# Gate chunks of the attention steps cut in two, with transposes, values and small products between the parts

## The chip, the cores and the metric

The kernel runs on one core of one Trainium2 chip. The metric is the device time of one execution in microseconds (us); the median of three runs is taken. A core has a matrix engine (TensorE, PE in the profile, with its weight loads as PEld), a vector engine (VectorE, DVE), a scalar engine (ScalarE, ACT), a general engine (GpSimd, POOL) and a queue that issues transfers (SyncE, SP). Each engine works through its own list of instructions in the order in which the program wrote it; semaphores make one engine wait for another.

## The reference, cut to what matters

One inference step of a two-layer decoder trunk for a prompt of 256 tokens and 8 samples of one token each (264 tokens together, `NT`). Each layer runs two token mixers on the same input, sparse attention and gated linear attention (GLA), scales each by a sigmoid gate per channel and adds them:

```
z = x @ p['w_in']
q, kv6, nsa_g, gq, gk, gv, g_lr, g_r, mg = jnp.split(z, SPLIT_POINTS, axis=-1)
...
m_a, m_c = jnp.split(mg, 2, axis=-1)
y = (jax.nn.sigmoid(m_a) * a + jax.nn.sigmoid(m_c) * c) @ p['w_out']
```

`mg` has 2048 columns, that is 16 chunks of 128. Nothing in the attention needs them, and they need nothing of the attention: their products are the work that the kernel lays between the pieces of the attention.

## The kernel before, in words

All tiles are kept transposed, 128 channels on the partitions and 264 tokens along the row. Weights arrive as float32. To multiply faster, a weight tile is split into a high part (ACT copies it into a rounded type, `split_gate_hi`) and a low part (DVE subtracts the high part from the weight, `split_gate_lo`, line L1563). A product is then the sum of three: high by high, high by low, low by high. For one chunk of 128 output channels there are eight values of k (`KD`, the 1024 inputs in pieces of 128), so `split_chunk` issues 8 x 3 = 24 matmuls (lines L677, L678, L679) into one PSUM bank of the pair `acc`. `gate_chunk(e)` is such a chunk for the gates: e = 12 to 27 are the sixteen chunks of `mg`. It first waits for the low part of its weights (`gate_lo_d`; for e = 14 and 15 GpSimd makes it, `gate_lo_p`), then for its bank.

The attention of the prompt runs in nine steps, k = 0 to 8, of two units (heads) each. The order on every engine is written out by hand. On PE a step is:

- `scores(k)` (L850): queries by keys into the banks `sc`
- `prob_tr(2k-2)`, `prob_tr(2k-1)` (L617, tile PS): transposes of the probabilities of the step before into the banks `tb`
- the even gate chunk, e = 2k + 14
- `values(k-1)` (L874, L880): probabilities by values
- small products that differ by step: log decays and compressed transposes (k = 0; L933, L936, L617), sample transposes and decays (k = 1; L617, L901, L956, L959), GLA scores and sample values (k = 2; L966, L914, L917, L919), state updates (k = 3; L974, L1008), GLA values and decays (k = 4; L984, L994, L956), and so on
- the odd gate chunk, e = 2k + 15, for k < 6

DVE's list for a step is: `unit_max` of the two new units (L1731 to L1733), `prob_in` of the two old ones (L1757, copies the transposed probabilities out of `tb`), at k = 2 and 5 the GLA factors, `unit_prob` of the two new units (L1740 to L1743), then `split_gate_lo(2k + 15)` for k of 1 and more, then the evacuations of the small products, and last `split_gate_lo(2k + 16)`. So the low part of the odd chunk of a step is made in that step, and that of the even chunk of the next step at its end:

```
if k < 8:
    unit_prob(2 * k)
    unit_prob(2 * k + 1)
if 1 <= k and 2 * k + 15 < GATES:
    split_gate_lo(2 * k + 15)
```

ACT's list is: `unit_exp` of the two new units (each waits for `prob_tr` of the unit two before, since it writes over the same buffer PS), `gate_sigmoid` of the even chunk (L1206 empties its bank), `pair_out`, the scalar part of the small products, `split_gate_hi(2k + 16)`, `gate_sigmoid` of the odd chunk, `split_gate_hi(2k + 17)` (L1215).

Of the kernel before, what the change touches and what calls it, by code (L numbers as in the profile page):

```python
# [21 lines left out]
KD = D // 128  # L22
# [79 lines left out]
def build(nc, A, O):  # L102
# [18 lines left out]
    def slot_of(l, t):  # L121

        return (l * TILES + t) % RING

    def gate_tile(e):

        return T_GLA + e // 2 if e < 12 else T_MG + (e - 12) // 2

    def gate_name(e):

        return f"gla{e}" if e < 8 else f"gr{e - 8}" if e < 12 else f"mg{e - 12}"
# [14 lines left out]
    with ExitStack() as ctx:  # L146
# [34 lines left out]
        x_hi, x_lo = x_parts[:, 0], x_parts[:, 1]  # L181
# [3 lines left out]
        def gate_hi(e):  # L185

            if e < 22:
                a = (0 if e < 12 else 8 * NT) + 4 * NT * (e % 2)
                flat = mg_flat[:, a:a + 1024]
            else:  # L190
                flat = v1_flat[:, 1024 * (e % 2):1024 * (e % 2) + 1024]
            return flat.rearrange("p (k n) -> p k n", k=KD)
# [417 lines left out]
        def _(pe):  # L610
# [27 lines left out]
            for l in range(LAYERS):  # L638
                def wait(sem_, value):

                    pe.wait_ge(sem_, value)

                def take(bk, name):

                    wait(bk.done, bk.free(l, name))
                    return bk.bank(name)
# [24 lines left out]
                def split_chunk(name, w, n, hi, lo, k0=0, kn=KD, first=True, last=True):  # L671

                    bank = acc.bank(name)
                    if first:
                        wait(acc.done, acc.free(l, name))
                    for k in range(kn):
                        mm(bank[:, 0:NT], w[0](k0 + k, n), hi(k0 + k), start=(first and k == 0), stop=False)  # L677
                        mm(bank[:, 0:NT], w[0](k0 + k, n), lo(k0 + k), start=False, stop=False)  # L678
                        ins = mm(bank[:, 0:NT], w[1](k0 + k, n), hi(k0 + k), start=False, stop=(last and k == kn - 1))  # L679
                    if last:  # L680
                        ins.then_inc(acc.ready, 1)
                    return ins
# [11 lines left out]
                            if k == KD - 1:  # L694
                                ins.then_inc(acc.ready, 1)

                def gate_chunk(e):

                    name, n = gate_name(e), e % 2
                    hi, lo = gate_hi(e), wlo[slot_of(l, gate_tile(e))]  # L700
                    if e in (14, 15):
                        wait(gate_lo_p.sem, gate_lo_p.at(l, e - 13))
                    else:
                        wait(gate_lo_d.sem, gate_lo_d.at(l, e + 1 if e < 14 else e - 1))
                    split_chunk(name, ((lambda k, _: hi[:, k, :]), (lambda k, _: lo[:, k, 128 * n:128 * n + 128])), n,
                                lambda k: x_hi[:, k, :], lambda k: x_lo[:, k, :])

                split_pair(["q0", "q1"], split_in(T_Q), lambda k: x_hi[:, k, :], lambda k: x_lo[:, k, :],
                           lambda k: wait(x_lo_d.sem, x_lo_d.at(l, k + 1)))
# [22 lines left out]
                def rows_tr(i):  # L732
# [8 lines left out]
                    ins.then_inc(tb.ready, 1)  # L741

                gate_chunk(0)
                rotate(4)
                small_part(0)
# [98 lines left out]
                def scores(p):  # L844

                    t, c = p // 4, p % 4
                    bs = [take(sc, f"sc{2 * p + g}") for g in range(2)]
                    for br in range(2):
                        for g in range(2):
                            ins = mm(bs[g][:, 256 * br:256 * br + 128 * (t + 1)], qR[64 * g:64 * g + 64, c, 128 * t:128 * t + 128],  # L850
                                     kvT[64 * g:64 * g + 64, 2 + 2 * br, 0:128 * (t + 1)], start=True, stop=True)
                            if br == 1:
                                ins.then_inc(sc.ready, 1)

                def prob_tr(u):
                    t = u // 8
                    wait(u_prob.sem, u_prob.at(l, u + 1))
                    b = take(tb, f"pt{u}")
                    for br in range(2):
                        for kb in range(t + 1):  # L860
                            n = br * (t + 1) + kb
                            ins = tr(b[:, 128 * n:128 * n + 128], PS[:, u % 2, br, 128 * kb:128 * kb + 128], 0, 128)
                    ins.then_inc(tb.ready, 1)

                def values(p):

                    t, c = p // 4, p % 4
                    b = take(ob, f"o{p}")
                    wait(tb.done, tb.emptied(l, f"pt{2 * p + 1}"))
                    if p == 4:  # L870
                        wait(tb.done, tb.emptied(l, "pc11"))
                    o = [b[64 * g:64 * g + 64, 0:128] for g in range(2)]
                    for g in range(2):
                        mm(o[g], vc[:, 8, 64 * g:64 * g + 64], PTc[:, 4 * g + c, :], start=True, stop=False)  # L874
                    for br in range(2):
                        for kb in range(t + 1):
                            for g in range(2):
                                c0 = (3 + 2 * br) * 128 + 64 * g
                                end = br == 1 and kb == t
                                ins = mm(o[g], kvtok[:, kb, c0:c0 + 64], PT[:, g, br * (t + 1) + kb, :], start=False, stop=end)  # L880
                    ins.then_inc(ob.ready, 1)

                def compressed_tr(t):
                    wait(c_prob.sem, c_prob.at(l, t + 1))
                    for a in range(2):
                        b = take(tb, f"pc{t}{a}")
                        for i in range(4):
                            ins = tr(b[0:NWIN, 128 * i:128 * i + 128], CS[:, t, 4 * a + i, :], 0, 128)
                        ins.then_inc(tb.ready, 1)
# [39 lines left out]
                def log_decays():  # L929
                    b = take(tb, "la01")  # L930
                    wait(acc.done, acc.emptied(l, "small"))
                    for g in range(2):
                        ins = mm(b[:, 256 * g:256 * g + 256], small[0:RANK + 1, 128 * g:128 * g + 128], wa2[:, :], start=True, stop=True)  # L933
                    ins.then_inc(tb.ready, 1)
                    b = take(tb, "la2")
                    mm(b[0:NS, 0:256], small[0:RANK + 1, SEQ:NT], wa2[:, :], start=True, stop=True).then_inc(tb.ready, 1)  # L936
# [97 lines left out]
                for k in range(9):  # L1034
                    if k < 8:
                        scores(k)
                    if k >= 1:
                        prob_tr(2 * k - 2)
                        prob_tr(2 * k - 1)
                    if k == 5:  # L1040
                        compressed_tr(1)
                    if k < 8:
                        gate_chunk(2 * k + 14 if k < 7 else 27)
                    if 1 <= k < 8:
                        values(k - 1)
                    if k == 0:
                        log_decays()
                        compressed_tr(0)
                    elif k == 1:
                        sample_probs()  # L1050
                        sample_decays()
                        decays(0)
                    elif k == 2:
                        gla_scores(0)
                        sample_values()
                    elif k == 3:
                        sample_rows_tr()
                        gla_update(0, 0)
                        gla_update(0, 1)
                    elif k == 4:  # L1060
                        gla_values(0)
                        decays(1)
                    elif k == 5:
                        head_squares(0)
                        gla_scores(1)
                    elif k == 6:
                        gla_update(1, 0)
                    elif k == 7:
                        sample_output()
                        gla_values(1)  # L1070
                        gla_update(1, 1)
                        sample_output_tr()
                    elif k == 8:
                        head_squares(1)
                        values(7)
                    if k in updates_at:
                        sample_update(updates_at[k])
                    if k < 6:
                        gate_chunk(2 * k + 15)
                head_squares(2)  # L1080


# [990 lines left out]
```

## Time and profile before

| | us |
|---|---|
| three runs | 1053.91, 1055.88, 1056.93 |
| median | 1055.88 |
| profiled execution | 1057.43 |
| its span | 1055.7 |
| PE busy in the span | 948.2 |
| DVE busy | 672.9 |
| ACT busy | 498.6 |

A row of the timeline gives start, duration, engine, source line, operation, output and inputs with shapes, and the number of instructions merged in it; in brackets stands how long the engine sat idle before it, and who released it. Matmuls overlap in the pipeline, so the time that one costs is read from start to start, not from its duration. "PEclk" is the granted TensorE clock as a share of the full 2.4 GHz; 0.50 is 1.2 GHz.

### The profile page before, as it was taken

To read this page: it belongs to the slowest core of one execution; us is meant where nothing else is said; L and a number is where in the kernel's file an instruction comes from. 1 tells how busy PE (TensorE), PEld (TensorE's weight loads), DVE (VectorE), ACT (ScalarE), POOL (GpSimd) and SP (SyncE) were. 2 spreads that over 40 slices of the span, in tenths; PEclk is the share of its full clock that TensorE was granted. 3 is DMA by queue.
4 is the path that set the end of the run, shared out by engine and by line. 5 is a ranking of instruction groups with operands and counts; after the bars stand their busy time and mean duration, and the time that the engine had idled before them with its cause. 6 is when DMAs were issued, how large, how long until landed. Compare 5 with 4: busy or idle time off the path is not lost.

```text
span 1055.7 us, 18713 instructions
## 1 busy us (share of the span) xinstructions
PE 948.2 (90%) x7551; PEld 873.7 (83%) x7551; DVE 672.9 (64%) x1267; ACT 498.6 (47%) x982; POOL 136.2 (13%) x204
## 2 busy tenths in 40 slices
PE   2898998989897999999979889999889799999993
PEld 1887777877797999999978777887769799999992
DVE  5457668768677776544464766866867676754434
ACT  3432335554556666443453232555456665643432
POOL 5001721000103000001230153200010300000110
PEclk9999998989998999999989999999999899999997
DMA  9485952222343565555747594322235445655521
GB/s 245 117 212 167 217 194 80 82 80 56 110 160 120 163 197 169 191 176 184 186 120 214 158 236 166 108 68 73 75 90 173 142 141 179 194 168 198 166 76 41
DMA packets 159224, 155.55 MB, mean 147 GB/s; under 512 B 21282, under 2 KB 154754, under 8 KB 159074
## 3 DMA queue, kind: packets, MB, share of 16 engines
q1 hardware_dynamic: 155634, 142.44, 46.2%
q0 software_dynamic: 3504, 11.91, 3.7%
q8 instruction: 60, 0.98, 0.4%
q14 instruction: 26, 0.21, 0.1%
HBM read 149.27 MB, written 9.24 MB: 150 GB/s over the span
## 4 chain that ended last, share of the span: by engine, by line
PE 73%; DVE 15%; ACT 4%; issue 3%; SPq 3%; DMA 2%; POOL 0%; ACTq 0%; DVEq 0%
PE acc L677 18%; PE acc L678 18%; PE acc L679 18%; PE tr L617 3%; PE sc L805 3%; PE acc L654 2%; DVE wlo L1518 1%; DVE st L1732 1%; DVE wlo L1563 1%; SPq L450 1%; DMA PS<-in_cache_win_kv 1%; PE sc L850 1%; PE acc L691 1%; DVE PT L1757 1%; PE acc L693 1%
## 5 line engine op out<-in xcount | busy, mean ns | idle before, releaser
L1518 DVE TENSOR_TENSOR wlo<-wt,whi 128x1024 fp32r<-128x1024 f32 x176 | 212.4, 1244 | 111.0 <-ACT whi L1169 109.6
L1169 ACT ACTIVATE whi<-wt 128x1024 fp32r<-128x1024 f32 x176 | 176.7, 1048 | 96.0 <-PE acc L679 72.0
L677 PE MATMUL acc<-big_parts,whi 128*128 128x264 f32 x704 | 200.7, 285 | 1.1 <-DVE wlo L1518 0.7
L678 PE MATMUL acc<-big_parts,whi 128*128 128x264 f32 x704 | 199.6, 283 | 0.0
L679 PE MATMUL acc<-big_parts,wlo 128*128 128x264 f32 x704 | 199.4, 283 | 0.0
L679 PE MATMUL acc<-x_parts,wlo 128*128 128x264 f32 x576 | 167.9, 292 | 0.0
L677 PE MATMUL acc<-h_parts,whi 128*128 128x264 f32 x480 | 136.4, 284 | 1.0 <-DVE wlo L1518 1.0
L678 PE MATMUL acc<-h_parts,whi 128*128 128x264 f32 x480 | 136.0, 283 | 0.0
L679 PE MATMUL acc<-h_parts,wlo 128*128 128x264 f32 x480 | 135.9, 283 | 0.0
L677 PEld LDWEIGHTS acc<-big_parts,whi 128*128 128x128 f32 x704 | 132.6, 188 | 2.3 <-DVE wlo L1518 1.5
L678 PEld LDWEIGHTS acc<-big_parts,whi 128*128 128x128 f32 x704 | 132.6, 188 | 0.1
L679 PEld LDWEIGHTS acc<-big_parts,wlo 128*128 128x128 f32 x704 | 132.0, 188 | 0.0
L679 PEld LDWEIGHTS acc<-x_parts,wlo 128*128 128x128 f32 x576 | 113.2, 197 | 0.0
L677 PE MATMUL acc<-x_parts,h_parts 128*128 128x264 f32 x352 | 108.0, 307 | 4.8 <-DVE wlo L1563 4.8
L678 PE MATMUL acc<-x_parts,h_parts 128*128 128x264 f32 x352 | 103.2, 293 | 0.0
L1206 ACT ACTIVATE onT<-acc 128x264 f32<-128x264 f32 x96 | 37.4, 390 | 126.9 <-PE acc L679 116.0
L677 PEld LDWEIGHTS acc<-h_parts,whi 128*128 128x128 f32 x480 | 90.4, 188 | 1.4 <-DVE wlo L1518 1.4
L678 PEld LDWEIGHTS acc<-h_parts,whi 128*128 128x128 f32 x480 | 90.5, 188 | 0.0
L679 PEld LDWEIGHTS acc<-h_parts,wlo 128*128 128x128 f32 x480 | 90.0, 187 | 0.0
L1206 ACT ACTIVATE BIG<-acc 128x264 f32<-128x264 f32 x68 | 26.2, 388 | 109.2 <-PE acc L679 99.9
L677 PEld LDWEIGHTS acc<-x_parts,h_parts 128*128 128x128 f32 x352 | 69.9, 199 | 7.3 <-DVE wlo L1563 5.7
L1563 DVE TENSOR_TENSOR wlo<-wt,h_parts 128x1024 fp32r<-128x1024 f32 x40 | 48.9, 1227 | 39.6 <-ACT h_parts L1215 39.5
(320 smaller groups left out, 1764.6 us busy)
## 6 DMA issues: line engine op xcount, KB each, us to landing
wt<-in_mlp_w SPq DMA_DIRECT2D x64, 1024.0 KB, 5.3
wt<-in_w_in SPq DMA_DIRECT2D x34, 1024.0 KB, 5.4
wt<-in_w_out SPq DMA_DIRECT2D x8, 1024.0 KB, 5.3
BIG<-in_cache_nsa_kv SPq DMA_DIRECT2D x24, 256.0 KB, 5.1
wt<-in_w_in SPq DMA_DIRECT2D x16, 256.0 KB, 4.5
wt<-in_w_nsa_up SPq DMA_DIRECT2D x16, 256.0 KB, 3.9
wt<-in_w_gla_up SPq DMA_DIRECT2D x8, 512.0 KB, 4.9
out_win_kv_sample<-in_cache_win_kv POOLq DMA_DIRECT2D x2, 2040.0 KB, 12.9
```

The costliest lines, as they stand in the source:

```text
L450: sp.dma_start(stg[s % 3][64 * pg:64 * pg + 64, :, :], src).then_inc(cache_in[s % 3].sem, 16)
L617: return nc.tensor.transpose(out, in_, cst[p0:p0 + np_, C_ID + p0:C_ID + p0 + np_])
L654: ins = mm(bank[0:m, 0:NT], w(k, n), mv(k), start=(first and k == 0), stop=(last and k == kn - 1))
L677: mm(bank[:, 0:NT], w[0](k0 + k, n), hi(k0 + k), start=(first and k == 0), stop=False)
L678: mm(bank[:, 0:NT], w[0](k0 + k, n), lo(k0 + k), start=False, stop=False)
L679: ins = mm(bank[:, 0:NT], w[1](k0 + k, n), hi(k0 + k), start=False, stop=(last and k == kn - 1))
L691: mm(o, w[0](k, n), hi(k), start=(k == 0), stop=False)
L805: mm(b[:, 0:270], wk, rows, start=(lp == 0), stop=(lp == 15))
L1169: A_(whi[hi_buf(t)][:, 4 * a:4 * a + 4, :], wt[slot_of(l, t)][:, 1024 * a:1024 * a + 1024].rearrange("p (k n) -> p k n", k=4), ACT.Copy).t ...
L1206: A_(dst, acc.bank(name)[0:m, 0:NT], func, **kw).then_inc(acc.done, 1)
L1518: V.tensor_tensor(wlo[slot_of(l, t)][:, 4 * a:4 * a + 4, :], wt[slot_of(l, t)][:, 1024 * a:1024 * a + 1024].rearrange("p (k n) -> p k n", ...
L1563: V.tensor_tensor(wlo[slot_of(l, t)][:, :, cols], wt[slot_of(l, t)][:, :].rearrange("p (k n) -> p k n", k=KD)[:, :, cols], gate_hi(e), ALU ...
```

## The change

`gate_chunk` can now issue a part of its chunk: `k0` is the first k and `kn` the number of them. The bank is taken at the first part and handed on at the last. In the steps, the even chunk is issued as four k directly behind `scores`, ahead of the transposes of the probabilities, and as four k behind these; the odd chunk as four k directly behind `values`, ahead of the small products, and four k behind these. The lists of DVE, ACT, GpSimd and SyncE are the same as before.

```
-                def gate_chunk(e):
+                def gate_chunk(e, k0=0, kn=KD):
...
                     split_chunk(name, ((lambda k, _: hi[:, k, :]), (lambda k, _: lo[:, k, 128 * n:128 * n + 128])), n,
-                                lambda k: x_hi[:, k, :], lambda k: x_lo[:, k, :])
+                                lambda k: x_hi[:, k, :], lambda k: x_lo[:, k, :], k0, kn, k0 == 0, k0 + kn == KD)
...
                 for k in range(9):
                     if k < 8:
                         scores(k)
+                        gate_chunk(2 * k + 14 if k < 7 else 27, 0, 4)
                     if k >= 1:
                         prob_tr(2 * k - 2)
                         prob_tr(2 * k - 1)
                     if k == 5:
                         compressed_tr(1)
                     if k < 8:
-                        gate_chunk(2 * k + 14 if k < 7 else 27)
+                        gate_chunk(2 * k + 14 if k < 7 else 27, 4, 4)
                     if 1 <= k < 8:
                         values(k - 1)
+                    if k < 6:
+                        gate_chunk(2 * k + 15, 0, 4)
                     if k == 0:
                         log_decays()
                         compressed_tr(0)
...
                     if k < 6:
-                        gate_chunk(2 * k + 15)
+                        gate_chunk(2 * k + 15, 4, 4)
```

PE's list in step 2, from `values` to the end of the step. First the kernel before; the 23 further matmuls of the odd chunk (e = 19), which only repeat the first, are left out at the end:

```order
L874 MATMUL o<-cv 64x128 [waits tr_done,o_done]
L880 MATMUL o<-PT,BIG 64x128 x4
L966 MATMUL tr<-BIG 128x128 [waits tr_done,g_q]
L914 MATMUL o<-BIG,Pn 32x128 [waits tr_done,o_done,val_copied,val_in]
L917 MATMUL o<-Vs,PTs 32x128 x16
L919 MATMUL o<-cv,PTcs 32x128 x4
L677 MATMUL acc<-x_parts,h_parts 128x264 [waits acc_done,gate_lo_d]
L850 MATMUL sc<-BIG 128x128 [waits sc_done]
```

And the same place in the changed kernel; of each half chunk its first matmul stands:

```order
L874 MATMUL o<-cv 64x128 [waits tr_done,o_done]
L880 MATMUL o<-PT,BIG 64x128 x4
L677 MATMUL acc<-x_parts,h_parts 128x264 [waits acc_done,gate_lo_d]
L966 MATMUL tr<-BIG 128x128 [waits tr_done,g_q]
L914 MATMUL o<-BIG,Pn 32x128 [waits tr_done,o_done,val_copied,val_in]
L917 MATMUL o<-Vs,PTs 32x128 x16
L919 MATMUL o<-cv,PTcs 32x128 x4
L677 MATMUL acc<-x_parts,h_parts 128x264 [waits gate_lo_d]
L850 MATMUL sc<-BIG 128x128 [waits sc_done]
```

The wait for the low part of chunk 19 (`gate_lo_d`) moved from behind the GLA scores and sample values (L966 to L919) to ahead of them.

PE's list at the head of step 3. Before, the transposes of PS come directly behind the scores:

```order
L850 MATMUL sc<-BIG 128x128 x3
L617 MATMUL tr<-cst,PS 128x128 [waits tr_done,u_prob]
L617 MATMUL tr<-cst,PS 128x128
L677 MATMUL acc<-x_parts,h_parts 128x264 [waits acc_done,gate_lo_d]
L874 MATMUL o<-cv 64x128 [waits tr_done,o_done]
```

In the changed kernel a half chunk, with the wait for its low part, stands ahead of them:

```order
L850 MATMUL sc<-BIG 128x128 x3
L677 MATMUL acc<-x_parts,h_parts 128x264 [waits acc_done,gate_lo_d]
L617 MATMUL tr<-cst,PS 128x128 [waits tr_done,u_prob]
L617 MATMUL tr<-cst,PS 128x128
L677 MATMUL acc<-x_parts,h_parts 128x264 [waits gate_lo_d]
L874 MATMUL o<-cv 64x128 [waits tr_done,o_done]
```

Here the transposes of the probabilities moved behind the wait for the even chunk's low part and behind 12 matmuls.

## Rows read from the trace of the kernel before

**Rows 1.** Busy time by stretch: stretch, length, PE, PEld, DVE, ACT, POOL, PEclk, DMA

```profile
165.00:275.00 110.00, 97.75 (x929) 82.38 (x929) 80.57 (x231) 57.29 (x158) 4.02 (x6) 0.95 0.27 75
671.00:781.00 110.00, 97.37 (x929) 82.06 (x929) 80.89 (x232) 57.77 (x158) 4.02 (x6) 0.95 0.27 75
212.00:217.00 5.00, 5.00 (x24) 5.00 (x24) 2.73 (x7) 0.00 (x0) 0.00 (x0) 0.50 0.00 0
```

**Rows 2.** Timeline of PE, steps 1 to 3 of the first layer

```profile
177.00 0.71 PE L850 MATMUL sc<-BIG 64*128 64x128 f32 x8
...
179.09 0.39 PE L677 MATMUL acc<-x_parts,h_parts 128*128 128x264 f32 x1 [0.80 <-DVE wlo L1563]
...
183.16 0.46 PE L617 MATMUL tr<-cst,Sp 64*128 64x64 f32 x4
...
185.38 0.26 PE L617 MATMUL tr<-cst,xla 8*128 8x8 f32 x2 [1.39 <-DVE PTcs L1776]
...
189.97 0.71 PE L850 MATMUL sc<-BIG 64*128 64x128 f32 x8
190.62 0.66 PE L617 MATMUL tr<-cst,PS 128*128 128x128 f32 x4
191.03 0.37 PE L677 MATMUL acc<-x_parts,h_parts 128*128 128x264 f32 x1
191.23 0.28 PE L678 MATMUL acc<-x_parts,h_parts 128*128 128x264 f32 x1
...
194.10 0.43 PE L874 MATMUL o<-cv 15*64 15x128 f32 x4
...
195.24 0.72 PE L966 MATMUL tr<-BIG 64*128 64x128 f32 x8
...
202.74 0.71 PE L850 MATMUL sc<-BIG 64*128 64x128 f32 x8
```

**Rows 3.** Timeline of DVE, steps 0 to 2 of the first layer

```profile
172.29 0.69 DVE L1782 COPY xla<-tr 128x512 f32<-128x512 f32 x1 [0.55 <-PE tr L933]
...
177.83 1.21 DVE L1563 TENSOR_TENSOR wlo<-wt,h_parts 128x1024 fp32r<-128x1024 f32 x1
...
183.43 1.22 DVE L1563 TENSOR_TENSOR wlo<-wt,h_parts 128x1024 fp32r<-128x1024 f32 x1
...
189.24 1.23 DVE L1563 TENSOR_TENSOR wlo<-wt,h_parts 128x1024 fp32r<-128x1024 f32 x1 [1.64 <-ACT h_parts L1215]
...
196.93 1.22 DVE L1563 TENSOR_TENSOR wlo<-wt,h_parts 128x1024 fp32r<-128x1024 f32 x1
...
201.12 1.23 DVE L1563 TENSOR_TENSOR wlo<-wt,h_parts 128x1024 fp32r<-128x1024 f32 x1 [1.80 <-ACT h_parts L1215]
```

**Rows 4.** Timeline of PE and DVE, steps 3 to 5 of the first layer

```profile
207.84 0.44 PE L617 MATMUL tr<-cst,PTs 128*128 128x128 f32 x2
...
207.98 1.22 DVE L1563 TENSOR_TENSOR wlo<-wt,h_parts 128x1024 fp32r<-128x1024 f32 x1
...
209.70 0.65 PE L974 MATMUL tr<-BIG 64*64 64x128 f32 x8 [0.83 <-DVE onT L1848]
...
211.75 0.59 PE L677 MATMUL acc<-x_parts,h_parts 128*128 128x264 f32 x1
...
217.32 1.25 PE L850 MATMUL sc<-BIG 64*128 64x256 f32 x8
...
223.74 1.13 PE L984 MATMUL o<-BIG 128*128 128x128 f32 x8 [0.67 <-ACT onT L1370]
...
223.91 1.22 DVE L1563 TENSOR_TENSOR wlo<-wt,whi 128x1024 fp32r<-128x1024 f32 x1
...
235.56 1.12 PE L617 MATMUL tr<-cst,CS 128*15 128x128 f32 x8 [2.38 <-DVE PT L1757]
...
240.90 0.70 PE L950 MATMUL sc<-BIG,cst 128*128 128x512 f32 x1
...
241.25 1.22 DVE L1563 TENSOR_TENSOR wlo<-wt,whi 128x1024 fp32r<-128x1024 f32 x1
```

More of the change, by code:

```diff
@@ L695, in split_pair, with gate_chunk @@
                                 ins.then_inc(acc.ready, 1)
-                def gate_chunk(e):
+                def gate_chunk(e, k0=0, kn=KD):
                     name, n = gate_name(e), e % 2
@@ L705, in gate_chunk @@
                     split_chunk(name, ((lambda k, _: hi[:, k, :]), (lambda k, _: lo[:, k, 128 * n:128 * n + 128])), n,
-                                lambda k: x_hi[:, k, :], lambda k: x_lo[:, k, :])
+                                lambda k: x_hi[:, k, :], lambda k: x_lo[:, k, :], k0, kn, k0 == 0, k0 + kn == KD)
                 split_pair(["q0", "q1"], split_in(T_Q), lambda k: x_hi[:, k, :], lambda k: x_lo[:, k, :],
@@ L1036, in _ @@
                         scores(k)
+                        gate_chunk(2 * k + 14 if k < 7 else 27, 0, 4)
                     if k >= 1:
@@ L1042, in _ @@
                     if k < 8:
-                        gate_chunk(2 * k + 14 if k < 7 else 27)
+                        gate_chunk(2 * k + 14 if k < 7 else 27, 4, 4)
                     if 1 <= k < 8:
                         values(k - 1)
+                    if k < 6:
+                        gate_chunk(2 * k + 15, 0, 4)
                     if k == 0:
@@ L1078, in _ @@
                     if k < 6:
-                        gate_chunk(2 * k + 15)
+                        gate_chunk(2 * k + 15, 4, 4)
                 head_squares(2)
```

## The prediction

> **What bounds the kernel now.** I read the busy time by stretch first. The attention steps take the stretches from 165 to 275 us and, in the second layer, from 671 to 781. In each 110 us PE is busy for 97.75 and 97.37 us and DVE for 80.57 and 80.89 [rows 1]. So PE sets the pace but is not alone: some 12 us per layer are idle PE, and DVE has only 30 us of air. The two layers are alike to half a microsecond, so I work out the first and double it. The mean granted clock is 0.95 in both, and the third row shows a full stretch at 0.50 (1.2 GHz).
>
> Then I read the timeline of PE from step to step. Scores start at 177.00, 189.97 and 202.74: a step is some 13 us [rows 2]. A whole chunk at full clock goes from 191.03 to 194.10, 3.07 us. Where PE waits, the brackets say for whom, and it is nearly always DVE: 0.80 us for the low part of chunk 16 (`wlo`), 1.39 for a bank of the sample transposes [rows 2], 0.83, and 2.38 for the copy of the probabilities [rows 4]. The kernel is a close race between PE and DVE. Last I read when DVE finishes each low part (L1563), and compared it with where PE needs it [rows 3, 4].
>
> **The change part by part.** No work is added or removed. Every one of 13 chunks per layer becomes two halves (the even ones of steps 1 to 7, the odd ones of steps 0 to 5). What each part costs:
>
> *The split itself.* The second matmul of a chunk follows the first after 0.20 us [rows 2], and the other 23 gaps share 2.87 us, 0.125 each. So starting a chunk costs some 0.08, and leaving it no more than that. A split costs between nothing (if switching from a score or a transpose to another small product costs the same today) and 0.2; I take 0.15. That is 2 us per layer if PE were never idle. A half chunk is 1.6 us.
>
> *The wait of the even chunk moves up.* Its low part is the last thing DVE makes in the step before. PE now asks for it right behind the scores, and has done only half an odd chunk since the small products, from which DVE's and ACT's last work comes. That takes 1.6 us of cover and the 0.41 of the transposes (190.62 to 191.03) away.
> - Step 0 to 1: `log_decays` now comes behind a half odd chunk, 1.5 us later. DVE was already waiting for it (0.55 idle, L1782 at 172.29), and from there works without a break to the low part of chunk 16, 177.83 + 1.21 = 179.04 [rows 3]. It becomes 180.5. PE stands there from 177.65. So the chunk starts 1.5 later and the transposes, which today fit into that wait, follow it: 1.9 us.
> - Step 1 to 2: today the chain from the decays (behind 185.38) over ACT's exponentials and the high part to the low part of 18 ends at 189.24 + 1.23 = 190.47 and PE needs it at 191.03 [rows 2, 3]. The margin of 0.56 loses 0.41 and 1.6: a wait of 1.4.
> - Step 2 to 3: the low part of 20 ends at 201.12 + 1.23 = 202.35 [rows 3], scores end at 202.74 + 0.65 = 203.4. Margin 1.05, less 1.6: 0.55. For the later steps I take 0.3 each, half of it, since their scores are longer (256 columns).
>
> *The wait of the odd chunk moves up.* This is the main term. DVE makes the odd chunk's low part right behind `unit_prob`, while PE does the values and the small products; the small products are the cover. PE now asks for it at the end of `values`. The end of `values` beside the end of the low part, today:
> - step 1: 183.16 and 183.43 + 1.22 = 184.65, 1.5 apart
> - step 2: 195.24 and 196.93 + 1.22 = 198.15, 2.9 [rows 2, 3]
> - step 3: 207.84 and 209.20, 1.35
> - step 4: 223.74 - 0.67 = 223.07 and 225.13, 2.05
> - step 5: 240.90 and 242.47, 1.55, and here more: PE's 2.38 of waiting ahead of the compressed transposes are filled by the half chunk, so `values` comes 1.6 earlier against DVE: 3.1 [rows 4]
>
> Both sides of each pair slip together, because both hang on the scores; only the split (0.15) shortens it. So the waits are 1.35, 2.8, 1.3, 1.9 and 3.1. What is queued behind this wait are the small products, and ACT and DVE wait for those to make the next even chunk's parts: nothing is got back.
>
> *What is saved.* The 1.39 of step 1 shrinks to 0.25, since DVE is idle by then; 0.83 in step 3, 0.67 in step 4 and 1.6 of the 2.38 in step 5 go [rows 2, 4], some 0.7 of smaller ones in step 5. In step 3 the odd chunk took from 211.75 to 217.32, 5.57 us in place of 3.07, at a granted clock of 0.50 [rows 1, 4], and the updates before it some 0.4 too long. That came behind almost 4 us of sample transposes and state updates with a wait between. With 12 matmuls ahead of them the clock may stay up: 2.9.
>
> The sum for the first layer, as slip of the scores of the next step: step 1, 1.9 + 1.35 - 1.15 + 0.3 = 2.4. Step 2, 1.4 + 2.8 + 0.3 = 4.5, together 6.9. Step 3, 0.55 + 1.3 + 0.3 - 0.83 - 2.9 = -1.6, 5.3. Step 4, 0.3 + 1.9 + 0.3 - 0.67 = 1.8, 7.1. Step 5, 0.3 + 3.1 + 0.3 - 1.6 - 0.7 = 1.4, 8.5. In the last steps there is no odd chunk and DVE sets the end; I take 8.2 of slip there. Two layers: 16.4 us.
>
> *The clock in the new gaps.* The sum above has PE at full clock throughout. But PE now stands still for 2.9 us in step 1, and in steps 2 and 5 for 2.8 and 3.1 with only `values` (about 1) before. The trace shows no idle stretch as long inside the steps. Behind one, the clock may be at 1.2 GHz. A half chunk then costs (5.57 - 3.07) / 2 = 1.25 more [rows 2, 4], twice that if it stays down for the next half, nothing if it holds. I take 1.6 and four falls in both layers, of six such gaps: 6.4 us. The ends are 0 and 6 x 2.5 = 15.
>
> Sum: 16.4 + 6.4 = 22.8. The profiled execution took 1057.43 for a span of 1055.7, 1.5 above the median of the runs, 1055.88. A difference holds for either; from the median it gives 1078.7, so **1079 us**.
>
> A rule speaks against my sign. The Trainium skill, "TensorE: Matmul & The Clock Gate", Part 4 on PE-mode transpose, says that a transpose doesn't count as PE being busy in the way a matmul does. The slow chunk at 211.75, behind transposes and products of 8 rows, agrees. By the rule alone the new order, which puts real matmuls between the transposes, would only win; that is the third rival.
>
> **The rivals.**
> - *The waits come, the clock holds.* 16.4 alone: 1072. For it: the half chunks are spread more evenly than whole ones. Against it: gaps of near 3 us of pure idling. 0.18.
> - *The clock stays low behind most gaps.* Then the small products run slower too (the updates before 211.75 did), and these lie on the chain to the next even chunk: 15 and more, 1071 + 15 to 20, some 1090. 0.10.
> - *Faster: the clock is kept and the waits are small.* Place: the odd chunk behind `values`. Without its waits (10.45 per layer) the change saves in the first layer 2.9 of clock and 4.9 of PE's waits against 2.0 of splits and 4.5 of the even chunk's waits: -1.3 per layer, some 1053. It decides where the five odd waits sum to less than 1.3 us. For it: DVE has 30 us of air per layer. Against: the low part is behind `unit_prob` in DVE's list, which needs this step's scores, however much air there is. 0.05.
> - *Half of the waits only*, because DVE, once PE waits more, runs ahead: 16.4 / 2 and two falls, 1067. 0.10. It can't run far ahead, since each `unit_max` waits for scores.
> - *No difference*: waits only change places. 0.03.
>
> **How the numbers follow.** My case, new waits with some falls of the clock, has 0.54 and gives 1074 to 1087. Range: from the case of half the waits to that of the low clock, 1067 to 1090, leaves some 2 in 10 out. No change of this kernel under 0.3% (3 us) can be told from none. Faster has the third rival's 0.05, same 0.03 and the edge of the half case, 0.04, slower the rest, 0.91.
>
> **What would show it.** In the profile after, PE's odd first matmul (L677 with `gate_lo_d`) in steps 1 to 5 should show waits for DVE's L1563 of 1.3 to 3 us, five per layer, 8 to 11 us in all; waits for L1563 in total some 30 us over both layers, where today the longest is 0.80. Scores of step 3 should start some 7 us later than 202.74, those of step 4 some 5 later than 217.32. The bank waits of rows 4 should be gone. The granted clock should show no fall near 211, and new ones near 180, 204 or 249. The prediction is wrong if DVE's low parts come earlier against `values` than today, for instance if the transposes' delay doesn't hold up `unit_exp`; or if the clock's gain is larger than one fall per layer.

## The result: 3.3% slower, twice the waits' worth

The changed kernel takes 1090.83 us (median of 4 runs, 1090.10 to 1091.15) against 1055.51 us of the kernel before, a ratio of 1.0333 with a 95% interval of 1.0318 to 1.0349: 35.3 us slower. I had said 1079, at most 1090. The sign was right, the size was not: 35.3 in place of 22.8.

The busy line of the page after, and the busy time of the attention steps in both layers (columns as in rows 1):

```profile
PE 962.5 (88%) x7551; PEld 885.8 (81%) x7551; DVE 672.7 (62%) x1267; ACT 496.9 (46%) x982; POOL 136.0 (12%) x204
```

```profile
164.00:293.00 129.00, 106.42 (x929) 89.51 (x929) 81.91 (x235) 57.41 (x159) 4.02 (x6) 0.88 0.24 67
686.00:815.00 129.00, 106.66 (x929) 89.76 (x929) 81.73 (x234) 56.89 (x158) 4.02 (x6) 0.88 0.23 66
```

The same 929 matmuls now fill 129 us instead of 110 [rows 1]. Two numbers moved: the idle time of PE grew from 12 to 23 us per layer, and the granted clock fell from 0.95 to 0.88, so that the same matmuls are busy for 9 us longer.

Who PE waits for, in the whole span (us in total, times, longest):

```profile
PE acc L677 <- DVE wlo L1566: 31.9, 20, 3.0
...
PE o L874 <- DVE PT L1760: 3.3, 2, 1.7
...
PE tr L617 <- DVE PT L1760: 1.3, 2, 0.7
```

L1566 is the L1563 of before, three lines further down. I had forecast some 30 us of waits for it. The same line in the trace before:

```profile
PE acc L677 <- DVE wlo L1563: 4.8, 4, 1.6
```

So the prediction's "today the longest is 0.80" holds inside the attention steps only. Two waits of 1.6 us stand ahead of the attention (at 89.26 and 594.05 us), and they are among the 20 of the changed kernel too; some 27 us are new.

The timeline of PE after, steps 1 to 3 of the first layer, which answers to rows 2:

```profile
176.03 0.71 PE L850 MATMUL sc<-BIG 64*128 64x128 f32 x8
179.55 0.59 PE L677 MATMUL acc<-x_parts,h_parts 128*128 128x264 f32 x1 [2.81 <-DVE wlo L1566]
...
182.35 1.06 PE L617 MATMUL tr<-cst,PS 128*128 128x128 f32 x4
183.06 0.57 PE L677 MATMUL acc<-x_parts,h_parts 128*128 128x264 f32 x1
...
185.83 0.43 PE L874 MATMUL o<-cv 15*64 15x128 f32 x4
186.19 0.66 PE L880 MATMUL o<-PT,BIG 128*64 128x128 f32 x8
187.10 0.39 PE L677 MATMUL acc<-x_parts,h_parts 128*128 128x264 f32 x1 [0.25 <-DVE wlo L1566]
...
193.27 0.72 PE L850 MATMUL sc<-BIG 64*128 64x128 f32 x8
195.26 0.39 PE L677 MATMUL acc<-x_parts,h_parts 128*128 128x264 f32 x1 [1.28 <-DVE wlo L1566]
...
198.81 0.43 PE L874 MATMUL o<-cv 15*64 15x128 f32 x4
199.18 0.66 PE L880 MATMUL o<-PT,BIG 128*64 128x128 f32 x8
202.72 0.59 PE L677 MATMUL acc<-x_parts,h_parts 128*128 128x264 f32 x1 [2.89 <-DVE wlo L1566]
...
211.86 0.71 PE L850 MATMUL sc<-BIG 64*128 64x128 f32 x8
213.00 0.39 PE L677 MATMUL acc<-x_parts,h_parts 128*128 128x264 f32 x1 [0.42 <-DVE wlo L1566]
...
219.05 0.39 PE L677 MATMUL acc<-x_parts,h_parts 128*128 128x264 f32 x1 [1.48 <-DVE wlo L1566]
...
219.52 0.28 PE L677 MATMUL acc<-x_parts,h_parts 128*128 128x264 f32 x1
219.65 0.36 PE L678 MATMUL acc<-x_parts,h_parts 128*128 128x264 f32 x1
219.80 0.42 PE L679 MATMUL acc<-x_parts,wlo 128*128 128x264 f32 x1
220.02 0.42 PE L677 MATMUL acc<-x_parts,h_parts 128*128 128x264 f32 x1
```

And steps 5 and 7 with the end of the attention, which answers to rows 4:

```profile
241.52 1.13 PE L850 MATMUL sc<-BIG 64*128 64x256 f32 x8
...
246.06 1.11 PE L617 MATMUL tr<-cst,CS 128*15 128x128 f32 x8 [0.68 <-DVE PT L1760]
...
253.03 0.39 PE L677 MATMUL acc<-x_parts,whi 128*128 128x264 f32 x1 [3.01 <-DVE wlo L1566]
...
269.35 1.14 PE L850 MATMUL sc<-BIG 64*128 64x256 f32 x8
...
276.14 0.43 PE L874 MATMUL o<-cv 15*64 15x128 f32 x4 [1.67 <-DVE PT L1760]
...
280.07 2.04 PE L984 MATMUL o<-BIG 128*128 128x128 f32 x8 [0.74 <-ACT BIG L1317]
...
293.07 1.13 PE L654 MATMUL acc<-onT,wt 128*128 128x264 f32 x4 [2.26 <-issue]
```

All waits but one stand where the order of the lists put them: 2.81 (I had 2.9), 1.28 (1.4), 2.89 (2.8), 0.42 (0.55), 1.48 (1.3), 1.95 in step 4 (1.9), 3.01 (3.1), and 2.38 shrank to 0.68 (0.78 left). The one is the odd wait of step 1, 0.25 at 187.10 where I had 1.35: the half chunks ahead of it ran slowly and so came later against DVE. In the filled kernel below, where they run at full clock, it is 1.48. So the bracketed numbers don't explain the miss. The durations do. The half chunk at 179.55 takes until 182.35, 2.80 us for 12 matmuls, the next one from 183.06 to 185.83 again 2.77, where I had 1.6 for each. The small products of step 7 (L984) take 2.04 in place of 1.13. The granted clock in these places, first layer:

```profile
180.00:185.00 5.00, 5.00 (x25) 5.00 (x25) 3.15 (x12) 1.50 (x8) 0.00 (x0) 0.50 0.11 39
203.00:206.00 3.00, 3.00 (x14) 2.76 (x16) 0.00 (x0) 0.00 (x0) 0.00 (x0) 0.50 0.00 0
220.00:223.00 3.00, 3.00 (x22) 2.67 (x22) 0.52 (x4) 0.00 (x0) 0.00 (x0) 0.50 0.03 5
254.00:257.00 3.00, 3.00 (x9) 1.52 (x7) 0.00 (x0) 0.00 (x0) 0.00 (x0) 0.50 0.03 5
278.00:287.00 9.00, 8.26 (x69) 6.94 (x60) 1.07 (x7) 1.92 (x5) 0.93 (x2) 0.50 0.21 64
```

The last stretch is one whose order the change did not touch: sample outputs and GLA values of step 7. Before, the same work ran at full clock:

```profile
258.00:274.00 16.00, 12.42 (x144) 9.84 (x142) 9.56 (x27) 7.07 (x21) 4.02 (x6) 1.00 0.39 100
```

### The profile page after: what moved, and what is told of

Same layout as the page of the kernel before. It is cut to its first block, busy times and chain, and to the rows that moved or that the text cites. A ratio compares the mean times of both kernels' runs of the same rounds, so it can differ in the third digit from the quotient of the medians.

```text
span 1088.3 us, 18713 instructions
## 1 busy us (share of the span) xinstructions
PE 962.5 (88%) x7551; PEld 885.8 (81%) x7551; DVE 672.7 (62%) x1267; ACT 496.9 (46%) x982; POOL 136.0 (12%) x204
## 3 DMA queue, kind: packets, MB, share of 16 engines
q1 hardware_dynamic: 155634, 142.44, 44.7%
## 4 chain that ended last, share of the span: by engine, by line
PE 69%; DVE 18%; ACT 4%; issue 3%; SPq 3%; DMA 1%; POOL 0%; ACTq 0%; DVEq 0%
PE acc L677 18%; PE acc L678 17%; PE acc L679 17%; PE tr L617 3%; DVE wlo L1566 3%; PE sc L805 3%; PE acc L654 2%; SPq L450 1%; DVE wlo L1521 1%; DMA PS<-in_cache_win_kv 1%; DVE st L1735 1%; PE acc L691 1%; PE acc L692 1%; PE acc L693 1%; DVE Sst L1843 1%
## 5 line engine op out<-in xcount | busy, mean ns | idle before, releaser
L679 PE MATMUL acc<-x_parts,wlo 128*128 128x264 f32 x576 | 170.2, 295 | 0.0
L677 PE MATMUL acc<-x_parts,h_parts 128*128 128x264 f32 x352 | 110.7, 314 | 21.5 <-DVE wlo L1566 21.5
L679 PEld LDWEIGHTS acc<-x_parts,wlo 128*128 128x128 f32 x576 | 115.5, 200 | 0.0
L678 PE MATMUL acc<-x_parts,h_parts 128*128 128x264 f32 x352 | 104.9, 298 | 0.0
L677 PE MATMUL acc<-x_parts,whi 128*128 128x264 f32 x224 | 68.1, 304 | 15.9 <-DVE wlo L1566 10.4
L1566 DVE TENSOR_TENSOR wlo<-wt,h_parts 128x1024 fp32r<-128x1024 f32 x40 | 49.1, 1231 | 43.9 <-ACT h_parts L1218 43.8
```

The costliest lines, as they stand in the source:

```text
L1566: V.tensor_tensor(wlo[slot_of(l, t)][:, :, cols], wt[slot_of(l, t)][:, :].rearrange("p (k n) -> p k n", k=KD)[:, :, cols], gate_hi(e), ALU ...
```

## The experiments

Theory W: PE waits for the low parts of the weights, since the waits were moved ahead of the small products from which DVE's and ACT's next work comes; and the clock that falls in those waits is a cost of its own. Theory S, the rival: the cutting itself costs, or the later transposes hold up the exponentials. A third question is whether the clock's falls are a cost beyond the waits or only a sign of them. A fall is a stretch in which the granted clock goes from 1.00 to 0.50. All medians below are compared with runs of the kernel before on the same chip, 1054.4 to 1055.8 us.

**Only the even chunks cut.** In the changed kernel:

```
-                    if k < 6:
-                        gate_chunk(2 * k + 15, 0, 4)
...
-                        gate_chunk(2 * k + 15, 4, 4)
+                        gate_chunk(2 * k + 15)
```

> Only the even chunks are cut (their first half ahead of the transposes of the probabilities); the odd chunks are whole again and stand behind the small products, as before the change. Theory W (the loss is PE's waiting for the low parts of the weights, mostly the odd ones, because the wait was moved ahead of the small products, and the clock that falls in those waits): the small products start as early as before, so the low parts come as before, step 5 fills 1.6 us of its wait per layer, seven splits cost 1 us per layer: within 4 us of the kernel before, 1052 to 1059. Theory S (the loss comes from the cutting itself and from the transposes that come later and hold up the exponentials): half or more of the 35 us stays, 1070 and more.

Measured: 1064.71 us, ratio 1.0096 (1.0062 to 1.0131). Between both theories' numbers. The waits behave as W says: PE waits 6.0 us for low parts, 4 times, against 4.8 us and 4 times before. What I had not seen is where the 1.6 us that step 5 "fills" go. PE comes to the state updates earlier than DVE does and stands there instead, and the clock falls in that place, in both layers:

```profile
243.97 1.67 PE L1008 MATMUL tr<-BIG 8*64 8x128 f32 x16 [1.73 <-DVE BIG L1830]
245.57 0.59 PE L677 MATMUL acc<-x_parts,whi 128*128 128x264 f32 x1
...
251.15 0.70 PE L850 MATMUL sc<-BIG 64*128 64x256 f32 x4
```

```profile
245.00:251.00 6.00, 6.00 (x30) 5.58 (x27) 2.77 (x7) 0.00 (x0) 0.00 (x0) 0.50 0.01 3
```

The whole chunk 25 takes 5.58 us instead of 3.1; step 5 takes 19.1 us instead of 16.4. The wait was not removed but moved, and in its new place the clock fell. Step 5 gives 5.5 of the 10 us in the two layers; where the rest comes from stays open.

**Only the odd chunks cut.** In the changed kernel:

```
-                        gate_chunk(2 * k + 14 if k < 7 else 27, 0, 4)
...
-                        gate_chunk(2 * k + 14 if k < 7 else 27, 4, 4)
+                        gate_chunk(2 * k + 14 if k < 7 else 27)
```

> Only the odd chunks are cut (first half directly behind the values, ahead of the small products); the even chunks are whole and stand behind the transposes, as before the change. Theory W: the five waits for the odd low parts per layer (1.4 to 3 us each in the changed kernel's trace) remain, the even ones lose cover too: 1078 to 1090. Theory S: less than half of the loss, below 1073, since the transposes are back in their place and only six of thirteen cuts are left.

Measured: 1086.35 us, ratio 1.0277 (1.0234 to 1.0319). As W says. The waits for low parts are 24.6 us in 15. The transposes are back in their old place and 32 us of loss are still there: Theory S falls as the main cause. That the even cuts cost 10 us by themselves, the run before this one shows. The cutting alone is cheap: step 6, which has one cut chunk and no new wait, takes 8.24 us in the changed kernel and 8.12 with only the even chunks cut, against 8.13 before, so at most 0.1 us for a split.

**The odd low part made earlier on DVE.** PE's list as in the changed kernel:

```
                         prob_in(2 * k - 2)
                         prob_in(2 * k - 1)
+                    if 1 <= k and 2 * k + 15 < GATES:
+                        split_gate_lo(2 * k + 15)
...
                         unit_prob(2 * k + 1)
-                    if 1 <= k and 2 * k + 15 < GATES:
-                        split_gate_lo(2 * k + 15)
```

> The changed kernel with PE's list untouched; on DVE the low part of the odd chunk is made directly behind the copies of the transposed probabilities, ahead of the scaling of the new ones, instead of behind it. Theory W: PE's odd waits (steps 2, 3, 4, 5) nearly vanish, and the clock falls that come behind them too; the even waits stay. 1090.8 less some 18 of waits less 3 to 8 of clock: 1064 to 1072, and the rows of PE waiting for the low part fall from 31.9 us to some 12. Theory S: no change within 5 us, since the list of PE is the same.

Measured: 1059.0 us, ratio 1.0043 (1.0025 to 1.0061). One line moved on another engine gives back 32 of the 35 us. The waits fell to 12.7 us in 10, as expected; the time fell further than I had said, since steps 3 to 5 now take 40.0 us, less than before the change (44.7 in the first layer, 43.1 in the second), and the clock does not fall in them.

**Filler matmuls ahead of the three longest waits.** This kernel computes the same and adds work that is thrown away: 12 matmuls into the bank that the chunk is about to start over.

```
                     hi, lo = gate_hi(e), wlo[slot_of(l, gate_tile(e))]
+                    if k0 == 0 and e in (16, 19, 25):
+                        wait(acc.done, acc.free(l, name))
+                        for i in range(12):
+                            mm(acc.bank(name)[:, 0:NT], x_hi[:, i % KD, 0:128], x_hi[:, 0, :], start=True, stop=True)
```

> The changed kernel with 12 extra matmuls (high part of the input by itself, into the accumulator bank that the chunk is about to start over) ahead of the waits of chunks 16, 19 and 25, the three longest of each layer. They take 1.5 us of waits of 2.8 to 3 us. If the falls of the clock behind these waits cost time of their own: the falls near 179, 203 and 254 us vanish, half chunks behind them take 1.7 us again instead of 2.2 to 2.9, and 3 to 5 us per layer come back: 1080 to 1085. If the falls cost nothing that the waits don't already cost: 1089 to 1092. In both cases the waits themselves, measured with the filler, stay.

Measured: 1077.15 us, ratio 1.0215 (1.0195 to 1.0234); runs of 1072.63, 1077.09, 1077.21 and 1078.14. More work, 13.7 us less time. The profiled one is the fastest, and two stretches of its first layer are at full clock:

```profile
174.00:184.00 10.00, 8.07 (x70) 7.04 (x69) 9.16 (x29) 7.39 (x19) 0.00 (x0) 1.00 0.34 105
190.00:284.00 94.00, 79.34 (x812) 66.20 (x811) 62.77 (x172) 45.89 (x125) 4.02 (x6) 1.00 0.29 79
```

Between the two, in step 1, one fall is left: from 185 to 188 us the clock is at 0.51, behind an odd wait of 1.48 us that was 0.25 in the changed kernel, and the step takes 17.1 us, near the 17.2 without the filler. In the second layer step 1 takes 15.8 us and the fall is in step 3. Even so the falls cost time of their own, and more than the 3 to 5 us per layer that I had given them.

**Step 0's odd chunk whole.** In the changed kernel `gate_chunk(15)` stands uncut behind the small products:

```
-                    if k < 6:
+                    if 1 <= k < 6:
                         gate_chunk(2 * k + 15, 0, 4)
...
+                    if k == 0:
+                        gate_chunk(15)
-                    if k < 6:
+                    elif k < 6:
                         gate_chunk(2 * k + 15, 4, 4)
```

> The changed kernel, only step 0's odd chunk whole again behind the small products. Theory W: the log decays start 1.5 us earlier, DVE finishes the low part of chunk 16 earlier by as much, PE's wait there falls from 2.8 to 1.3 us, and the clock fall behind it (near 179 us) may go: 3 to 7 us for both layers, 1084 to 1088. Theory S: one cut of 13 less, 0.3 us for both layers: no difference.

Measured: 1085.68 us, ratio 1.0290 (1.0272 to 1.0307), 5 us less, as W says. Step 1 takes 14.3 us in both layers instead of 17.2.

**Steps 3 to 5 cut, their odd low parts first.** From the changed kernel:

```
+    CUT = (3, 4, 5)
...
+                        if k in CUT:
+                            gate_chunk(2 * k + 14, 0, 4)
...
-                    if k < 6:
+                    if k in CUT:
                         gate_chunk(2 * k + 15, 0, 4)
...
+                    if k in CUT:
+                        split_gate_lo(2 * k + 15)
```

(the last two lines on DVE behind `prob_in`; the other steps on both engines as in the kernel before.)

> Only steps 3, 4 and 5 are cut, and in these DVE makes the odd low part ahead of the scaling of the new probabilities; steps 0 to 2, 6 and 7 are as before the change. In the run with the low parts made first these three steps took 40.0 us against 44.7 and 43.1 before. If the cut helps where no wait comes with it: 3 to 5 us per layer less than before, 1046 to 1050. If what those steps gain is lost elsewhere (a fall of the clock in the tail): 1053 to 1058.

Measured: 1049.3 us, ratio 0.9947 (0.9930 to 0.9964): faster than before the change. Steps 3, 4 and 5 take 10.98, 13.21 and 15.33 us (before 14.58, 13.70, 16.37), and no fall is left in them. The fall was the larger part of step 3's gain: without one, the order of before takes 11.68 us there (the filled kernel before, below).

**The same cut, DVE's list as before.** The last two lines taken out again.

> The same steps 3, 4 and 5 cut, DVE's list as before. Theory W: the three odd waits of 1.5, 2.0 and 3.0 us are back in each layer with the fall behind the last: 8 to 10 us more than the run with the low part first, 1055 to 1062. Theory S: the same time as that run within 3 us.

Measured: 1067.27 us, ratio 1.0104 (1.0077 to 1.0132). 18 us more than the version above for one DVE instruction per step in another place; I had said 8 to 10. The waits are 18.2 us in 12, as against 5.3 us in 6. What I had left out is again the clock: in the profiled run, the slowest of the four with 1070.15 us, it falls in step 5 and in the tail of both layers (tails 23.8 and 21.3 us instead of 19.9) and in step 4 of the second (18.4 us). Here the tail of the first:

```profile
269.00:278.00 9.00, 8.26 (x53) 7.07 (x46) 1.84 (x8) 1.92 (x5) 2.00 (x4) 0.50 0.17 54
```

**Filler in the waits of the kernel before.** No chunk is cut.

```
+                        filler(gate_name(24), 14)
                         compressed_tr(1)
...
                         sample_probs()
+                        filler(gate_name(17), 8)
                         sample_decays()
...
                         gla_update(0, 0)
+                        filler(gate_name(21), 6)
                         gla_update(0, 1)
```

(`filler(name, n)` waits for the bank and issues n matmuls as above.)

> The kernel before with extra matmuls only where PE stood still in its trace: 8 ahead of the sample decays in step 1 (wait 1.39 us), 6 between the two state updates of step 3 (0.83), 14 ahead of the compressed transposes of step 5 (2.38). If the clock's falls in the steps cost time of their own, those near 211, 692 and 719 us go, and with them 2.5, 1.5 and 1.4 us: 1049 to 1052. If not, 1055 to 1057, or some tenths more, since the filler runs a little over the waits.

Measured: 1049.15 us, ratio 0.9950 (0.9932 to 0.9969). Step 3, with the fall near 211 before, in this run: the six fillers (L701) lie in the wait between the state updates, and the whole chunk behind them runs from 210.19 to the scores at 213.31, 3.12 us in place of 5.57 [rows 4]:

```profile
207.08 0.66 PE L980 MATMUL tr<-BIG 64*64 64x128 f32 x8
207.67 0.99 PE L701 MATMUL acc<-x_parts 128*128 128x264 f32 x6
208.59 0.65 PE L980 MATMUL tr<-BIG 64*64 64x128 f32 x8
209.18 1.09 PE L1014 MATMUL tr<-BIG 8*64 8x128 f32 x16
210.19 0.39 PE L677 MATMUL acc<-x_parts,h_parts 128*128 128x264 f32 x1
```

**Control: only the 14 fillers of step 5 in the kernel before.** No fall stands behind that wait in the trace before.

> The kernel before with only the 14 filler matmuls ahead of the compressed transposes of step 5, a wait of 2.38 us behind which its clock does not fall. Control for the filler itself: within 1.5 us of the kernel before, 1053 to 1056. If the filler gains or loses by something other than the clock, it shows here.

Measured: 1056.2 us, ratio 1.0008 (0.9998 to 1.0019). In this wait the filler by itself neither gains nor costs (step 5 takes 16.4 us with and without it); what it gained above came with the clock.

**Filler only in the tail of the changed kernel.** `filler("up0", 12)` ahead of `values(6)`.

> The changed kernel with 12 filler matmuls only ahead of the values of step 7, where PE waits 1.67 us for DVE, and no other change. In its profile the tail (scores of step 7 to the first product behind the attention) takes 23.7 us in both layers, 10 of them at half clock, against 19.9 before. If those 3.8 us per layer are the clock's: tail 19.9, 1083 to 1085. If the tail is slow because DVE is late there: no difference, 1090.

Measured: 1088.36 us, ratio 1.0309 (1.0276 to 1.0343), runs from 1082.75 to 1091.67. The tail did what was expected: 19.8 and 19.9 us instead of 23.7, its first part at full clock:

```profile
269.00:284.00 15.00, 13.82 (x165) 11.77 (x162) 10.48 (x32) 5.47 (x18) 0.00 (x0) 1.00 0.26 72
```

But the median came down by 2.5 only. In the profiled run, 1086.8 us, the first layer has its fall in step 4 in place of step 3 (16.8 us instead of 15.2, and 13.0 instead of 14.4), and the second has one more at the end of step 5. The attention steps are some 6 us shorter in both layers together, the span only 3.3.

**Filler in the steps and in the tail.** Both edits together.

> The changed kernel with filler matmuls ahead of the waits of chunks 16, 19 and 25 and of the values of step 7. Theory W with the clock as a second term of its own: with the filler of the steps alone it took 1077.2 us in three of four runs and 1072.6 in the fourth, whose trace shows no fall in the tail. If a fall in the tail is the difference, all runs come near 1072 to 1074; what is left over the kernel before, 16 to 18 us, is then the waits by themselves. If the filler in the tail does nothing: 1077 again.

Measured: 1077.2 us, ratio 1.0196 (1.0171 to 1.0221), runs from 1075.15 to 1079.15. A miss: the tails are 19.8 us in both layers, and still the time is that of the filler in the steps alone. The profile has its falls elsewhere, in step 4 of the first layer (18.4 us instead of 15.2) and step 1 of the second:

```profile
234.00:240.00 6.00, 6.00 (x25) 4.65 (x26) 0.14 (x1) 2.17 (x7) 0.00 (x0) 0.50 0.00 0
705.00:711.00 6.00, 5.66 (x24) 4.41 (x24) 1.19 (x5) 1.19 (x4) 0.00 (x0) 0.50 0.00 0
```

Filling one thin place (a wait, or a row of small products) doesn't remove a fall for good while others are left; it can come in another.

**The best version with filler.** Steps 3 to 5 cut with low parts first, `filler(gate_name(17), 8)` in step 1 and `filler("up0", 12)` in step 7.

> The version with steps 3 to 5 cut and their odd low parts made first (1049.3 us), with filler matmuls added where its trace still shows PE standing: 8 ahead of the sample decays in step 1 (1.40 us, a fall of the clock behind it in the first layer) and 12 ahead of the values of step 7 (1.6 us). If both gains add: the fall near 186 us goes, 1 to 3 us less, 1046 to 1048.5. If the two only remove the same falls (that near 211): no difference from 1049 within 1.5.

Measured: 1045.46 us, ratio 0.9908 (0.9890 to 0.9926): 1% faster than before the change, the fastest of all. In its profile there is no fall from 170 us to the end of the first attention, nor in the second until the tail:

```profile
170.00:270.00 100.00, 92.79 (x925) 77.61 (x924) 75.92 (x212) 56.45 (x152) 4.03 (x6) 1.00 0.31 85
668.00:764.00 96.00, 91.04 (x911) 76.29 (x913) 72.72 (x202) 54.07 (x143) 2.69 (x5) 1.00 0.29 80
```

## Why the prediction was right in sign and wrong in size

The experiments give each step of both orders without a fall. For the changed order it is the shortest time in the change itself and its three filled runs. For the order of before it is the shortest time in the kernel before and its filled version, which gives step 3. One number is left out: in one profile step 2 of the changed order took 16.5 us, but behind a step 1 with a fall that took 18.4, and the two together are longer than the two of the table. A step is from its first scores to the next step's; the tail is from the scores of step 7 to the first product behind the attention. In us, first layer / second layer:

| | before | before's order, no fall | after | after's order, no fall |
|---|---|---|---|---|
| step 0 | 11.6 / 11.2 | 11.2 | 11.2 / 11.4 | 11.2 |
| step 1 | 13.0 / 14.6 | 13.0 | 17.2 / 17.3 | 15.8 |
| step 2 | 12.8 / 12.8 | 12.8 | 18.6 / 18.6 | 17.1 |
| step 3 | 14.6 / 13.2 | 11.7 | 14.4 / 14.4 | 13.0 |
| step 4 | 13.7 / 13.6 | 13.6 | 15.2 / 15.2 | 15.2 |
| step 5 | 16.4 / 16.4 | 16.4 | 19.6 / 19.6 | 18.0 |
| step 6 | 8.1 / 8.1 | 8.1 | 8.2 / 8.2 | 8.2 |
| tail | 19.9 / 19.9 | 19.9 | 23.7 / 23.7 | 19.8 |
| sum | 110.0 / 109.7 | 106.7 | 128.2 / 128.4 | 118.3 |

**The waits: right.** Two layers of the changed order without falls are 2 x 118.3 - 219.7 = 16.9 us longer than before; I had 16.4. It also holds step by step. The forecast slips of the first layer were 2.4, 4.5, -1.6, 1.8 and 1.4; the table has 2.8, 4.3, -1.6, 1.5 and 1.6. Waits and splits alone are 2 x (118.3 - 106.7) = 23.2 us; I had 16.4 and twice the 2.9 of clock, 22.2. That the odd wait is the main term, and that DVE's 30 us of air don't help it since the low part stands behind `unit_prob`, is shown by the run with the low part moved ahead, 1059.0. In the second layer there was luck in it: its step 3 took 13.2 us before and not 14.6, so there was no 2.9 to save there; instead it had two smaller costs of falls, 1.6 in step 1 and 1.5 in step 3.

**The clock: the step that failed.** "I take 1.6 and four falls in both layers, of six such gaps: 6.4 us." The price of a fall in a step was right: 17.2 - 15.8, 18.6 - 17.1, 14.4 - 13.0 and 19.6 - 18.0, all 1.4 to 1.6. The number was wrong: the clock fell in four steps of each layer, eight in place of four, and once more in each tail, where it cost 3.9. That is 2 x (128.3 - 118.3) = 20 us in place of 6.4. Two mistakes lie in it. I counted only the gaps that the change opened, though step 3 and the tail have gaps of their own (0.83 and 1.58 us in the trace before), where the clock can fall without the change: the control with only step 5 filled shows the tail of the kernel before with a fall in one layer (23.8 us). And I read a fall as something that follows a long wait of 2.8 us and more. In step 3 of the changed kernel it came behind a wait of 1.48, 0.6 us into the half chunk, where the matmuls go from 0.13 to 0.22 us apart (between 219.52 and 220.02 in the rows after); in step 4 a longer wait of 1.95 had no fall behind it, nor had the 2.38 of the kernel before. So the length of a wait alone does not say where the clock falls, and what does stays open.

**Elsewhere.** 16.9 + 20.0 is 37, the spans differ by 1088.3 - 1055.7 = 32.6. The other 4.4 came back outside the attention steps: 0.5 ahead of the first scores, 2.2 between the two attentions, 1.6 behind the second. At least part is the clock once more. Before, it fell right at the end of the attention (mean 0.76 over 274 to 281 us), and the next products ran at half rate; after, it had just come back (1.00 over 288 to 294).

**The saving in step 3.** I had "- 2.9" for a fall that goes, and 14.6 - 11.7 is 2.9. It went from 211, but another came at 220, within the half chunk behind the new wait. The rule of the Trainium skill that I weighed ("TensorE: Matmul & The Clock Gate", Part 4 on PE-mode transpose) says that a transpose doesn't count as PE being busy the way a matmul does. No run here separates it from idle time. The six real matmuls that kept the clock in step 3 of the filled kernel before also filled the wait of 0.83 us there, and in the changed kernel the fall at 220 came within real matmuls, ahead of the transposes of that place. The order that the rule favours did give 3.6 us in step 3 once the waits were gone (10.98 against 14.58), 2.9 of them the clock.

**The rivals.** "Faster: the clock is kept and the waits are small" is not what the change does, but it is what the changed order can do: with DVE's low parts moved along, three steps cut, it is 1049.3. I had the deciding point right, the odd wait. "The clock stays low behind most gaps", 1090 at a chance of 0.10, came nearest: its price of 15 to 20 us is what the falls cost. But only a part came as it says, by slow small products in the tail.

## What to carry to other kernels

- When work is moved up in one engine's list, its wait moves with it. Look up where its producer stands in the other engine's list, and move that too: here one DVE instruction per step was worth 18 us between two otherwise equal kernels.
- Work moved ahead of instructions that others wait for must have its own inputs ready. With the low parts late, steps 3 to 5 cut took 1067.3 us; with them made earlier, the same order on PE took 1049.3, less than the 1054.4 of the whole chunks.
- Cost the clock as a second bill beside the waits. Count every stretch of the region in which PE waits or has only small products, also those that the edit doesn't touch, and give the bill a wide range. Throw-away matmuls inside a wait that exists anyway tell the two bills apart; in the one control they cost nothing measurable (ratio 1.0008).

## What the runs showed that I had not expected

- Adding 72 useless matmuls to a kernel (12 for each of three chunks, in two layers) made it 13.7 us faster (1090.83 to 1077.15), and 56 in the kernel before gave 5 us (1049.15, ratio 0.9950), while 28 of them where no fall follows gave nothing (1.0008).
- In the changed kernel the dearest fall was the longest. In its tail the clock was low for about 10 us (0.50 for all of 278 to 287 us) and cost 3.9; in its steps it was low for some 3.5 to 7 us and cost 1.4 to 1.6. The fall in step 3 of the kernel before, low for about 7 us, cost 2.9. In step 1 a part of the price was hidden: the slow half chunks used up 1.2 us of the odd wait behind them (0.25 in place of 1.48).
- Falls move. Runs with the same list for the tail took 23.7 or 24.9 us there in some profiles and 19.8 in others, and one profile has 24.9 in the first layer and 19.8 in the second. A filler that cured the tail took only 2.5 us off the total, with a fall in step 4 instead. Why it picks one thin place rather than another in a given run stays open.
